# Down products of a feed-forward: one strip instead of two goes k tile by k tile behind the silu products

### What is the reference?

```python
def conv_ffn(h, w_up, w_dw, b_dw, w_down):          # first block, two layers
    u = h @ w_up
    u = causal_dwconv(u, w_dw, b_dw)                 # width 3, along the tokens
    gate, val = jnp.split(u, 2, axis=-1)
    return (jax.nn.silu(gate) * val) @ w_down

def swiglu(h, w_gate, w_up, w_down):                 # second block, two layers
    return (jax.nn.silu(h @ w_gate) * (h @ w_up)) @ w_down
```

### What was edited?

`Run` gets a number `together`, 2 unless it is given: how many of its first strips are multiplied in the gated order. The down runs of the feed-forwards give 1. Their second strip then follows in the ordinary order, as the third and fourth do. The number of products, loads and splits is unchanged, as are all other runs.

```diff
--- before.py
+++ after.py
@@ -338,13 +338,13 @@
 
 
 
-            def __init__(self, form, count, kt, pieces, take, width=STRIP, tokens=SEQ, gain=None):
+            def __init__(self, form, count, kt, pieces, take, width=STRIP, tokens=SEQ, gain=None, together=2):
                 self.form, self.kt, self.take = form, kt, take
                 self.strips = [Strip(form, kt, pieces(s), width, tokens, gain(s) if gain else None) for s in range(count)]
                 for s, st in enumerate(self.strips):
                     st.run, st.s = self, s
                 loads.extend(self.strips)
-                self.prepare = None
+                self.prepare, self.together = None, together
                 take.attach(self)
 
             def tile_steps(self, pe, tile, srcH, srcL):
@@ -412,7 +412,7 @@
             def multiply(self, pe, srcH, srcL, gate=None):
                 first = 0
                 if gate:
-                    first = min(2, len(self.strips))
+                    first = min(self.together, len(self.strips))
                     self.multiply_gated(pe, self.strips[:first], srcH, srcL, gate)
                 if self.prepare is not None:
                     self.prepare.statistics(pe)
@@ -1116,7 +1116,7 @@
                 for first, count in THIRDS:
                     go_up = Run("A", count, KD, up(first), TakeFF(first, conv))
                     go_down = Run("A", D // STRIP, count, plain(down, 0, first, count),
-                                  last if first + count == FT else TakeResidual(gain))
+                                  last if first + count == FT else TakeResidual(gain), together=1)
                     self.parts.append((go_up, go_down))
                 if isinstance(prepare, LateRoot):
                     self.parts[0][0].prepare = prepare
```

### What did one profiled run look like?

The page is one execution under the profiler, slowest core; times in us unless marked ns, Lnnn a source line. Parts: engine busy times, 40 slices in busy tenths (PEclk is TensorE's granted clock), DMA queues, the critical chain, the costliest instruction groups (busy, mean ns, idle before and its releaser), DMA issues.

```text
span 3061.0 us, 30785 instructions
## 1 busy us (share of the span) xinstructions
PE 2720.3 (89%) x12303; PEld 2068.2 (68%) x12303; DVE 1507.5 (49%) x2270; ACT 1080.4 (35%) x1606; POOL 9.7 (0%) x30
## 2 busy tenths in 40 slices
PE   4896689999989899999797978899997998799997
PEld 4661167778776577878685646778776774678785
DVE  3339747464635446455534464423336474623235
ACT  3330134232444433233424643422225463422223
POOL 0000000000000000000000000000000000000000
PEclk8979989999999999999897888999998997899998
DMA  3219723233222123323231002223222210233231
GB/s 121 83 69 367 278 55 97 83 96 87 93 76 70 42 69 96 97 86 87 76 87 55 1 1 55 69 83 96 83 83 83 56 56 14 69 97 94 74 101 49
DMA packets 326267, 262.61 MB, mean 86 GB/s; under 512 B 15433, under 2 KB 315234, under 8 KB 326126
## 3 DMA queue, kind: packets, MB, share of 16 engines
q1 hardware_dynamic: 324762, 257.34, 27.1%
q0 software_dynamic: 992, 3.17, 0.3%
q10 hardware_dynamic: 372, 0.14, 0.0%
HBM read 258.50 MB, written 2.12 MB: 85 GB/s over the span
## 4 chain that ended last, share of the span: by engine, by line
PE 79%; DVE 10%; ACT 5%; issue 2%; DVEq 2%; PEld 1%; PEldq 1%; ACTq 0%; SPq 0%; DMA 0%
PE ps L362 52%; PE ps L380 6%; PE ps L376 6%; PE ps L384 6%; DVE y L1692 3%; DVE wL L328 2%; PE ps L1247 2%; ACT wH L314 1%; PE ps L1278 1%; PE ps L1261 1%; ACT tmpB L1319 1%; PEld ps L2017 1%; PE ps L867 1%; DVEq L1694 1%; PE ps L1813 1%
## 5 line engine op out<-in xcount | busy, mean ns | idle before, releaser
L328 DVE TENSOR_TENSOR wL<-raw,wH 128x2048 fp32r<-128x2048 f32 (+1 forms) x186 | 416.1, 2237 | 997.6 <-ACT wH L314 996.8
L314 ACT ACTIVATE wH<-raw 128x2048 fp32r<-128x2048 f32 (+1 forms) x186 | 348.1, 1871 | 1128.1 <-PE ps L362 796.4
L362 PE MATMUL ps<-hH,wH 128*128 128x512 f32 (+1 forms) x1656 | 425.0, 399 | 0.0
L362 PE MATMUL ps<-hL,wH 128*128 128x512 f32 (+1 forms) x1656 | 421.9, 397 | 0.0
L362 PE MATMUL ps<-hH,wL 128*128 128x512 f32 (+1 forms) x1656 | 420.9, 396 | 0.0
L362 PEld LDWEIGHTS ps<-hH,wH 128*128 128x128 f32 x1656 | 311.3, 190 | 76.4 <-issue 2.9
L362 PEld LDWEIGHTS ps<-hL,wH 128*128 128x128 f32 x1656 | 310.1, 189 | 74.9 <-issue 1.2
L362 PEld LDWEIGHTS ps<-hH,wL 128*128 128x128 f32 x1656 | 309.2, 188 | 74.2 <-issue 1.0
L376 PE MATMUL ps<-gH,wH 128*128 128x512 f32 x480 | 158.8, 418 | 19.4 <-ACT wH L314 18.5
L380 PE MATMUL ps<-gH,wL 128*128 128x512 f32 x480 | 156.9, 413 | 10.7 <-DVE wL L328 10.7
L376 PE MATMUL ps<-hH,wH 128*128 128x512 f32 (+1 forms) x272 | 93.9, 439 | 48.0 <-ACT hH L988 31.2
(11 more groups left out here) (331 smaller groups left out, 3327.5 us busy)
## 6 DMA issues: line engine op xcount, KB each, us to landing
raw<-w_up SPq DMA_DIRECT2D x132, 512.0 KB, 5.2
mod_ring<-w_mod SPq DMA_DIRECT2D x64, 768.0 KB, 6.5
raw<-w_down SPq DMA_DIRECT2D x32, 1024.0 KB, 5.1
raw<-w_gate SPq DMA_DIRECT2D x44, 512.0 KB, 4.0
raw<-w_down SPq DMA_DIRECT2D x16, 768.0 KB, 4.5
raw<-w_in_even SPq DMA_DIRECT2D x9, 1024.0 KB, 5.1
raw<-w_out SPq DMA_DIRECT2D x8, 1024.0 KB, 5.4
raw<-w_in_odd SPq DMA_DIRECT2D x16, 512.0 KB, 5.1
```

Of the source, the lines that this page charges most:

```text
L314: last = act.activation(wH[:, st.slot, 0:st.size], raw[:, st.slot, 0:st.size], ACT.Copy)
L328: last = dve.tensor_tensor(wL[:, st.slot, 0:st.size], raw[:, st.slot, 0:st.size], wH[:, st.slot, 0:st.size].bitcast(F32), ALU.subtract)
L362: last = pe.matmul(dst, left, right, start=(t == 0 and k == 0), stop=(t == 2 and k == self.kt - 1))
```

### How fast was the old version?

| | |
|---|---|
| time, median of three | 3062.44 us (3061.46 to 3068.08) |
| the profiled execution: its own time / its span | 3062.7 us / 3061.0 us |
| TensorE busy (PE) | 2720.3 us, 89% |
| VectorE busy (DVE) | 1507.5 us, 49% |
| ScalarE busy (ACT) | 1080.4 us, 35% |
| DMA, mean over the span | 86 GB/s |
| granted TensorE clock, mean over the span | 0.932 |
| granted TensorE clock, 450 to 580 us (a feed-forward) | 1.00 |

### What did the forecast say?

TensorE was taken to bound the kernel, only its own gaps counting in the feed-forward stages. Gaps removed, 35 us, less new waits, 13 us, net 22 us: 3062.4 - 22 = 3040, say 3041 us, range 3034 to 3050 us.

### Did it help?

The kernel now needs 1.1% less time.

The changed kernel takes 3031.96 us (median of four, 3030.57 to 3033.59) where the kernel before took 3064.15 us beside it (3061.46 to 3068.08): a ratio of 0.9891, 95% interval 0.9876 to 0.9907, 32.2 us less. The forecast was 3041 us, 3034 to 3050 us.

The account below looks back on a forecast made before the run.

Parts of the forecast that it names:

- The size of the gap: Start of all twelve down products: waits for second strip's splits go, 3.2 us in eight, 2.4 in four, together 35 us.
- The cover that was given up: Down products' wait for the last silu product: new waits of 4 x 1.6 + 2 x 3.4 = 13 us, none in gated feed-forwards.
- The clock: Over roughly 1,485 us of feed-forward: denser products might cost 2% of clock, 30 us, about 3071 us; slower by over 0.2%: 0.03.
- nothing else moves: Beyond the gaps removed, the new waits and slack for later strips, no other time was expected to change.
- the earlier splits and loads of the later strips: Later strips of down products: slack gained, as strip 2's split waits for strip 0, ending some 10 us earlier; no gain counted.

### Why was the prediction right in its direction and too small?

**The cause.** A down run is the second product of a feed-forward over six or eight k tiles of its inner width, in four strips of weights; the kernel has twelve. Each of them began with a gap of TensorE, in two waits, for the weights of the second strip, whose splits into high and low parts can't start until the last strip of the product before is done. Taking the second strip out of the part that goes k tile by k tile removes these waits, and most of the stretches at half the clock that followed them. The kernel became 32.2 us faster, from 3064.15 to 3031.96 us. With these waits alone put back into the changed kernel, and its order of products kept, it took 3059.35 us, within 0.2% of the kernel before.

**The size of the gap, right.** It was read as 3.2 us with eight k tiles and estimated as 2.4 us with six. In the gated feed-forwards, where no new wait came, down runs became 3.2 us (48.23 to 44.98) and 2.3 us shorter (55.44 to 53.17).

**The cover that was given up, right.** With one strip TensorE reaches the last silu product sooner. It was to wait for it 1.6 us in four runs, 3.4 us in two, and not at all in the gated feed-forwards. The waits after are 1.46 us, 3.31 us and none. All waits together were to bring 22 us; the down runs compared at equal clock give 21.0 us.

**The clock, wrong: the step that failed.** The prediction said that nothing else moves, so the clock behind the gaps stood in its sum at nothing. It named the clock only as a way to a slower kernel, in which denser products would cost 2% of it. It went the other way. In the kernel before, seven of the twelve gaps were followed by 3.4 us at a granted clock of 0.50, each costing 1.3 to 1.5 us (down runs of 49.5 to 49.8 us beside 48.2 us); after the change two such stretches are left. Five fewer are 7.5 us. With products into a spare bank filling the gaps of the kernel before, so that TensorE waited as long but stayed busy, it took 3053.56 instead of 3063.44 us, and no down run had such a stretch. So the gaps cost about 10 us beyond their length (5 to 13 us by the interval). A hint stood in the profile before: the window from 450 to 580 us, with its clock of 1.00, held one of the two down runs of eight k tiles, out of eight, that had no such stretch. The next window, with the next down run, gives 0.99, and over 138 us that 0.01 is one such stretch (3.4 / 2 / 138 = 0.012):

```profile
584.00:722.00 138.00, 135.25 (x571) 108.12 (x570) 74.97 (x84) 43.63 (x44) 0.00 (x0) 0.99 0.31 91
```

The stretches here are granted 0.50, and what surrounds them 1.00. These levels agree with what the Trainium skill says in "TensorE: Matmul & The Clock Gate", section "What's actually happening": a clock gate is set by how busy TensorE has been, and the two states in its table are 1.2 and 2.4 GHz.

**The order of the products, no part of it that shows.** With the gap put back and filled as well, the changed kernel took 3054.79 us, 1.2 us from the kernel before with its gaps filled, and both have down runs of 48.2 us with eight k tiles. No gain from the earlier splits and loads of the later strips can be seen.

**What is left.** Waits of 21 us and a net of five stretches, 7.5 us, make 28.5 of the 32.2 us. From the 3062.4 us that the prediction started at, they lead to 3034 us, the lower end of its range. The other 3.5 us lie, in the two traces, ahead of every changed product, 2.7 us of them in the half-clock stretch of an unchanged stage, which only the trace of before has. That the measured 3031.96 us lie 2 us lower still is not shown to come from the change. In the medians, no run here settles whether the same few microseconds are chance; single executions of the kernel before ranged from 3054.0 to 3072.0 us. Open too is a median: with the waits put back the down runs with eight k tiles are as long in two traces as in the kernel before (48.2 us, and 49.8 us with a stretch at half the clock, 51.0 us in one place where it was twice as long), and six and seven of the twelve have such a stretch; yet nine of ten executions took 3057.6 to 3059.9 us, where the waits and the clock would make some 3067 us.

### What carries over to other kernels?

Where an order that goes k tile by k tile needs weights of a second strip that only now can be split, check both ends: the wait it brings at the start, and how long its products must last to cover the last input. Here the products of one strip lasted 8.4 us up to the last input with eight k tiles and 5.6 us with six. That was enough for gated activations (the last one ready 5.8 us after the start with eight) and short for convolved ones, by 1.46 us with eight k tiles (ready after 10.0 us) and by 3.31 us with six (9.0 us). With the two six-tile runs put back to two strips, these two became 2.8 and 1.3 us shorter, but the time of the whole, 3028.56 us, can't be told from 3031.96 us. Price a gap of TensorE by its length and by the granted clock in the stretch behind it, and read the clock in every instance, not in one.

### What did the runs show of the hardware?

- In the kernel before, two idle pieces of 1.68 and 1.07 us, with two products before, four between them and products at full pace behind, were followed by 3.4 us at a clock of 0.50 in six of the eight places with eight k tiles (1.25 and 0.53 us: in one of the four with six). In the changed kernel, one piece of 1.46 us was never followed by it (four places), one of 3.31 us both times.
- It is not the same from execution to execution: with the waits put back into the changed kernel, six and then seven down runs were hit; five places were hit both times, three only once. What decides it is not shown.
- A stage outside the change, at 440 us, has two idle pieces of the same length, 1.7 and 1.1 us. In eight traces in which nothing ahead of it differs, the clock fell to 0.50 there in six, for 6.8 us in five of them and for 3.4 us in one.
- Useless products into a spare bank, twelve to a gap with eight k tiles and eight with six, made the kernel 9.9 us faster (3063.44 to 3053.56 us) without touching a wait. After the change the two waits of 3.3 us are still followed by half-clock stretches; filling those was not tried.
